# Rotary partners from an exchange of rows in SBUF, in a hybrid attention and state-space layer on eight cores

## The chip, the cores and the metric

The kernel runs on the eight cores of one Trainium2 chip. Each core computes a quarter of the sequence of one of two batch rows, with no talk between the cores. The metric is the device time in microseconds (us) of the slowest core. Each core has TensorE (matrix products, into PSUM), VectorE, ScalarE, GpSimd, SyncE (here only a queue that issues DMAs) and 16 DMA engines; each engine runs its own instructions in order, and they meet at semaphores.

## The reference

One layer: a root-mean-square norm, one input projection to queries, keys, values and the input u of a state-space group, sliding-window attention with rotary positions on the first 16 of 64 dimensions of a head, the state-space group, an output projection, a convolutional feed-forward part and a last norm. What the change touches:

```python
hn = rms_norm(h, ln1_g)
proj = hn @ w_in + b_in
q = proj[..., :512].reshape(b, l, 8, 64)
k = proj[..., 512:640].reshape(b, l, 2, 64)
...
def partial_rotary(x, pos):          # half = 8, ROT_DIM = 16
    x1, x2 = x[..., :half], x[..., half:ROT_DIM]
    out = concat([x1 * cos - x2 * sin, x2 * cos + x1 * sin, x[..., ROT_DIM:]])
```

So a rotated dimension needs its own value and that of its partner, eight dimensions away. The score of a query and a key is a sum over the 64 dimensions, in whatever order they stand, if it is the same for both.

## The kernel before, in words

Activations stand with channels on the 128 partitions. A chunk of 128 query channels holds two heads; there are four chunks of queries (cj 0 to 3) and one of keys (cj 4), then one of values (5) and four of u. The partner of each dimension comes from products too: `win` holds 15 chunks of weights, five of them (10 to 14) the columns of chunks 0 to 4 with partners in each other's place and zeros where nothing is rotated. Each chunk of 512 KB is loaded into one of six buffers `wst` (`wload`, L1613), scaled by the norm's gain into bf16 `winu` (VectorE, L1084) or `winq` (GpSimd, L1508).

The sequence before and in the core's part is cut into eight windows of 1024 positions (`WIN`, in the order 5, 6, 7, 4, 3, 2, 1, 0), each of eight tiles of 128 rows. One list, `PLAN` (from `order()`), gives the order of steps, and each engine walks it and does its share. For tiles 0 to 23 a tile's steps are:

- SP: `xload(t)` (L1606) loads 512 KB of x into one of three buffers `xt`. In the kernel before SP doesn't walk `PLAN`: it issues the loads one after another, each as soon as the norm (`hn`) of the tile three earlier has been made.
- ScalarE: the square of tile n+2 with its row sums (L853), two small steps for the root (L859, L861), the copy of the transposed tile out of PSUM into `hnT` (L871), every second copy of turned u (L897).
- VectorE: the norm of tile n+1 (L1090), the bias step of u (L1106, later L1103), copies of turned u (L1306), the jobs' steps, and a few small steps on the state-space parameters (`arguments`, `matrices`; each waits for the one before).
- TensorE: the transposes of tile n (L546), the products for u of tile n-1 (L557), transposes of u (L565), the jobs' products (L590).

A *job* (`jobs(w)`) projects one chunk of the window before: "r" for a rotary chunk, "v" for values, "t" for the turned values. Only windows 5 (a part), 6 and 7 have jobs: window 5 has five rotary jobs of 128 or 256 columns in tiles 12 to 15, windows 6 and 7 ten each of 512 columns, in tiles 16 to 23 and 24 to 31, in two halves of five, one or two rotary jobs a tile. A rotary job before: TensorE makes 8 products of the chunk into one PSUM bank and 8 of its partner chunk into the next; VectorE (`rope`, L1127) adds the bias and multiplies by the cosine table `rct` into `tA`, and the same for the partner with the sine table `rst` into `tB`; GpSimd adds both into `qT` or `kT` in bf16 (L1529). `tA` and `tB` have two buffers each, the four PSUM banks of jobs are taken in turn and freed by VectorE's steps. After the last job of a half, GpSimd issues the loads of the next half's tables (`table_load`, L1734, L1735), and the next half's first `rope` waits for both.

After tile 31 come the attention tiles (L609 scores, L1157 maxima and so on), 18 steps, with the remaining tiles of u; then the scan, the gated unit, the output projection, and the feed-forward part (its products from 677 us on).

## Time and profile before

| | |
|---|---|
| median of 3 runs | 1156.08 us (1152.61 to 1195.94) |
| span of the profiled execution, slowest core | 1150.2 us |
| spans of the eight cores | 1140.1 to 1150.2 us |
| its own time | not given; the fastest run is 2.4 us above the span, the median 5.9 |
| TensorE, VectorE, ScalarE, GpSimd busy | 79%, 69%, 53%, 37% of the span |

The span runs from the first to the last instruction of a core; a run's time has some microseconds around it. Busy shares are means over stretches with very different limits, so the places below are read stretch by stretch. A row of the chain of waits says what the end waited for at that time; in groups of instructions the last part of a row is the time that the engine sat idle just before them and what ended it.

### The profile page before, as it was taken

The page shows a single profiled execution, that of the slowest core. Times are in us where ns is not written, and L with a number is a line of the kernel's source. Part 1 is how long each engine was busy: PE and PEld are TensorE (multiplying, and loading weights), DVE is VectorE, ACT ScalarE, POOL GpSimd, SP SyncE. Part 2 cuts the span into 40 slices and gives each one's busy share as a digit, 9 for nine tenths or more (in the row PEclk, how much of TensorE's full clock was granted, in tenths as well). Part 3 has the DMA queues.
Part 4 walks back from the last instruction along what each step waited for, and adds up shares of the span by engine and source line. Part 5 has one row for each costly group of instructions (what it writes and reads, how often), then busy time and mean ns, then how long its engine had stood idle before and what let it go on. Part 6 is the DMA issues. An engine that isn't in the chain of part 4 may idle for free.

```text
span 1150.2 us, 19210 instructions; the slowest of 8 cores (1140.1 to 1150.2 us)
## 1 busy us (share of the span) xinstructions
PE 913.4 (79%) x5568; PEld 479.8 (42%) x5568; DVE 796.1 (69%) x1296; ACT 610.0 (53%) x1228; POOL 425.2 (37%) x357
## 2 busy tenths in 40 slices
PE   2599998577776333443797789999999999999997
PEld 1265443244443212231233345555555555544443
DVE  3477767588886869985458878888888888532222
ACT  3674440388885666754544446666666666411111
POOL 1714463366620814552220005565555555200000
PEclk9899999699998556665899989999999999999999
DMA  8942372366690223339306643323323333133332
GB/s 246 301 149 93 129 174 65 74 166 166 172 212 4 51 25 74 74 102 216 123 1 209 210 167 112 110 111 111 110 111 111 110 115 120 61 125 113 110 115 88
DMA packets 52454, 141.89 MB, mean 123 GB/s; under 512 B 14760, under 2 KB 19368, under 8 KB 49136
## 3 DMA queue, kind: packets, MB, share of 16 engines
q1 hardware_dynamic: 45856, 127.81, 34.7%
q0 software_dynamic: 6496, 12.85, 6.6%
q8 instruction: 48, 0.79, 0.3%
q14 instruction: 54, 0.44, 0.2%
HBM read 128.50 MB, written 20.99 MB: 130 GB/s over the span
## 4 chain that ended last, share of the span: by engine, by line
PE 66%; DVE 14%; issue 8%; DMA 6%; SPq 3%; ACT 2%; DVEq 1%; POOL 0%; ACTq 0%; POOLq 0%
PE psum L809 27%; PE psum L835 13%; PE psum L557 6%; PE psum L590 4%; PE psum L768 3%; PE psum L778 2%; DMA xt<-xw 2%; DVE ptb L1287 2%; PE psum L735 2%; PE psum L745 1%; PE psum L565 1%; DMA rst<-ropes 1%; DVE xr L1448 1%; DMA gs<-Zp 1%; SPq L1640 1%
## 5 line engine op out<-in xcount | busy, mean ns | idle before, releaser
L809 PE MATMUL psum<-hn2T,wub 128*128 128x412 bf16 (+1 forms) x1760 | 309.5, 339 | 1.3 <-ACT hn2T L1036 1.3
L809 PEld LDWEIGHTS psum<-hn2T,wub 128*128 128x128 bf16 x1760 | 172.5, 98 | 137.6 <-issue 4.7
L1477 DVE SCALAR_TENSOR_TENSOR accv<-psum,cw_s,accv 128x410 f32<-128x410 f32 (+1 forms) x220 | 140.8, 640 | 54.0 <-ACT accv L1054 54.0
L1591 POOL TENSOR_TENSOR actT<-accg,accv 128x410 bf16<-128x410 f32 (+1 forms) x110 | 116.4, 1058 | 123.6 <-ACT accg L1059 112.9
L835 PE MATMUL psum<-wdb,actT 128*128 128x512 bf16 x704 | 152.1, 379 | 0.0
L557 PE MATMUL psum<-winu,hnT 128*128 128x512 bf16 x512 | 128.4, 397 | 19.6 <-ACT hnT L871 14.3
L1477 DVE SCALAR_TENSOR_TENSOR accg<-psum,cw_s,accg 128x410 f32<-128x410 f32 (+1 forms) x220 | 139.7, 635 | 4.3 <-ACT accg L1054 4.3
L1054 ACT ACTIVATE accv<-psum,cb_s,cw_s 128x410 f32<-128x410 f32 (+1 forms) x110 | 76.5, 695 | 78.5 <-PE psum L809 71.5
L835 PEld LDWEIGHTS psum<-wdb,actT 128*128 128x128 bf16 x704 | 68.9, 98 | 82.9
L1054 ACT ACTIVATE accg<-psum,cb_s,cw_s 128x410 f32<-128x410 f32 (+1 forms) x110 | 76.5, 695 | 28.2 <-PE psum L809 27.6
L590 PE MATMUL psum<-hnT,winq 128*128 128x512 bf16 (+2 forms) x440 | 85.7, 350 | 4.6 <-DVE tA L1127 4.6
L853 ACT ACTIVATE hnb<-xt 128x1024 bf16<-128x1024 f32 x64 | 67.5, 1055 | 35.3 <-DMA xt<-xw 31.2
L1072 ACT ACTIVATE osq<-ob 128x1024 bf16<-128x1024 f32 x16 | 16.9, 1058 | 125.4 <-DVE ob L1494 125.4
L1573 POOL CAST wub<-wus 128x2048 bf16<-128x2048 f32 x22 | 41.6, 1890 | 104.2 <-DMA wus<-wup 103.9
L557 PEld LDWEIGHTS psum<-winu,hnT 128*128 128x128 bf16 x512 | 48.6, 101 | 72.7 <-issue 29.2
L1494 DVE TENSOR_TENSOR ob<-psum,hr 128x512 f32<-128x512 f32 x32 | 22.1, 692 | 76.3 <-PE psum L835 73.5
L878 ACT ACTIVATE pbf<-psum,negm 128x129 bf16<-128x129 f32 x136 | 48.1, 380 | 48.9 <-DVE negm L1157 48.9
L1560 POOL TENSOR_SCALAR diag<-ident_b,dsk_s 128x128 bf16<-128x128 bf16 x32 | 39.1, 1222 | 78.0 <-PE psum L698 77.6
L1529 POOL TENSOR_TENSOR qT<-tA,tB 128x512 bf16<-128x512 f32 (+1 forms) x20 | 43.0, 2201 | 57.1 <-DVE tB L1127 57.1
L1059 ACT ACTIVATE accg<-accg 128x410 f32<-128x410 f32 (+1 forms) x110 | 58.9, 535 | 1.0 <-DVE accg L1477 1.0
L590 PEld LDWEIGHTS psum<-hnT,winq 128*128 128x128 bf16 x440 | 40.0, 98 | 45.9 <-issue 6.0
L768 PE MATMUL psum<-woutb,qT 128*128 128x512 bf16 (+1 forms) x136 | 34.7, 378 | 16.0 <-DVE xr L1448 16.0
(240 smaller groups left out, 1505.5 us busy)
## 6 DMA issues: line engine op xcount, KB each, us to landing
xt<-xw SPq DMA_DIRECT2D x64, 512.0 KB, 5.8
wus<-wup SPq DMA_DIRECT2D x22, 1024.0 KB, 5.8
wds<-wdown SPq DMA_DIRECT2D x22, 512.0 KB, 3.4
hnT<-xc POOLq DMA_DIRECT2D x40, 256.0 KB, 5.2
xr<-xo SPq DMA_DIRECT2D x16, 512.0 KB, 4.3
hs<-xr SPq DMA_DIRECT2D x16, 512.0 KB, 2.7
hr<-hs SPq DMA_DIRECT2D x16, 512.0 KB, 4.2
out<-ob SPq DMA_DIRECT2D x16, 512.0 KB, 2.9
```

The costliest lines, as they stand in the source:

```text
L557: ins = e.matmul(ps[u_bank(t)], h[:, dc, t % 8, :] if t < ND else hx(t)[:, dc * 128:(dc + 1) * 128], winu[:, dc, :], start=(dc == 0), stop ...
L590: ins = e.matmul(o[:, 0:num], winq[:, dc, ch * 128:(ch + 1) * 128], cols(hn, dc), start=(dc == 0), stop=(dc == 7))
L768: ins = e.matmul(ps[4 + 2 * hf][0:r, :], qTt[:, f, t0 + 120:t0 + 120 + r], woutb[:, f, hf * 512:(hf + 1) * 512], start=(f == 0), stop=(f = ...
L809: ins = e.matmul(ps[(2 * k + gv) % 8][:, 0:n + 2], wgt[:, dc, gv * 128:(gv + 1) * 128], hn2T[:, dc, t0:t0 + n + 2], start=(dc == 0), stop= ...
L835: ins = e.matmul(ps[b], actT[:, f, n * 128:(n + 1) * 128], wdb[:, f, hf * 512:(hf + 1) * 512], start=(f == 0), stop=(f == NFC - 1))
L853: e.activation(hnb[s] if t < ND else hnb[0], xt[s], AF.Square, scale=1.0 / 32, accum_out=sst[t % 8][:, 0:1]).then_inc(*up("sq", t))
L878: e.activation(pbf[n % 2][:, h, 0:129], ps[h // 2][:, h % 2 * 256:h % 2 * 256 + 129], AF.Exp, bias=negm[:, h:h + 1], accum_out=rsum[n % 2] ...
L1054: e.activation(acc[k % 3][:, 0:n], ps[(2 * k + gv) % 8][:, 2:n + 2], AF.Identity, bias=cb[:, ch:ch + 1], scale=cw3[:, ch, 2:3]).then_inc(* ...
L1059: e.activation(a, a, AF.Silu).then_inc(*up("silu", k))
L1477: e.scalar_tensor_tensor(a, ps[(2 * k + gv) % 8][:, 1 - i:n + 1 - i], cw3[:, ch, 1 - i:2 - i], a, ALU.mult, ALU.add).then_inc(*up("tap", ( ...
L1529: e.tensor_tensor(dst, a, b, ALU.add).then_inc(*up("rope_add", (w, h, cj)))
L1591: e.tensor_tensor(actT[:, fc, t0:t0 + n], accg[k % 3][:, 0:n], accv[k % 3][:, 0:n], ALU.mult).then_inc(*up("act_out", k))
```

## The change

The partner weights, their loads and their products are left out: `win` has ten chunks, and a rotary job has one group of 8 products. The weight columns of a head are permuted on the host, so that the 16 rotated dimensions stand on every fourth partition, a dimension and its partner four partitions apart (`dims`); the rows of the tables are permuted in the same way, queries and keys alike. A rotary job now goes: ScalarE adds the bias and copies the chunk from PSUM into `qs` (f32, three buffers); SP issues two DMAs within SBUF, one that copies the 16 partitions 4, 12, ... of `qs` to the partitions 0, 8, ... of `qsw` and one the other way (two buffers, whose other rows are zero from the start); VectorE multiplies `qs` by the cosines, waits for the exchange, and multiplies `qsw` by the sines; GpSimd adds as before. SP now walks `PLAN`, so that the loads of x and the exchanges stand in the order of tiles.

```diff
-    WCH = [(ch, i % 6) for i, ch in enumerate((6, 7, 8, 9, 4, 14, 0, 10, 1, 11, 2, 12, 3, 13, 5))]
+    WCH = [(ch, i % 6) for i, ch in enumerate((6, 7, 8, 9, 4, 5, 0, 1, 2, 3))]
...
-            for s, ch in (("rope_a", n), ("rope_b", 6 + n)) if kind == "r" else (("v_out", 5),):
-                b = acc_at[s, (w, h, n) if kind == "r" else (w, h)]
-                o = acc_bank(b)
-                for dc in range(8):
-                    ins = e.matmul(o[:, 0:num], winq[:, dc, ch * 128:(ch + 1) * 128], cols(hn, dc), start=(dc == 0), stop=(dc == 7))
-                ins.then_inc(*up("acc", b))
+            b = acc_at["q_out", (w, h, n)] if kind == "r" else acc_at["v_out", (w, h)]
+            o = acc_bank(b)
+            for dc in range(8):
+                ins = e.matmul(o[:, 0:num], winq[:, dc, n * 128:(n + 1) * 128], cols(hn, dc), start=(dc == 0), stop=(dc == 7))
+            ins.then_inc(*up("acc", b))
...
+        def queries(w, h, cj):
+            i = rope_order.index((w, h, cj))
+            b = acc_at["q_out", (w, h, cj)]
+            num = rope_cols(w, h, cj)[1]
+            if i == 0:
+                e.wait_ge(*at("memo", "k bias"))
+            if i >= 3:
+                e.wait_ge(*at("rope_a", rope_order[i - 3]))
+                e.wait_ge(*at(f"q_swap{(i - 3) % 2}", i - 3))
+            e.wait_ge(*at("acc", b))
+            e.activation(qs[i % 3][:, 0:num], ps[b % 4][:, 0:num], AF.Identity, bias=ball[:, cj:cj + 1]).then_inc(*up("q_out", (w, h, cj)))
...
-            for s, ps_b, dst, bias, tab in (("rope_a", b, tA, ball[:, cj:cj + 1], c_), ("rope_b", b + 1, tB, ball[:, 5 + cj:6 + cj], s_)):
-                e.wait_ge(*at("acc", ps_b))
-                o, x = dst[i % 2][:, 0:num], ps[ps_b % 4][:, 0:num]
...
-                e.scalar_tensor_tensor(o, x, bias, tab, ALU.add, ALU.mult).then_inc(*up(s, (w, h, cj)))
+            o, x, p, r = tA[i % 2][:, 0:num], qs[i % 3][:, 0:num], tB[i % 2][:, 0:num], qsw[i % 2][:, 0:num]
...
+            e.wait_ge(*at("q_out", (w, h, cj)))
+            e.tensor_tensor(o, x, c_, ALU.mult).then_inc(*up("rope_a", (w, h, cj)))
+            e.wait_ge(*at(f"q_swap{i % 2}", i))
+            e.tensor_tensor(p, r, s_, ALU.mult).then_inc(*up("rope_b", (w, h, cj)))
...
+        def swap(w, h, cj):
+            i = rope_order.index((w, h, cj))
+            num = rope_cols(w, h, cj)[1]
+            if i < 2:
+                e.wait_ge(*at("swap_zero", i))
+            else:
+                e.wait_ge(*at("rope_b", rope_order[i - 2]))
+            e.wait_ge(*at("q_out", (w, h, cj)))
+            for a, b in ((0, 4), (4, 0)):
+                e.dma_start(out=qsw[i % 2][a::8, 0:num], in_=qs[i % 3][b::8, 0:num]).then_inc(*up(f"q_swap{i % 2}", i, 16))
+        nxt = 3
+        for step, n in PLAN:
+            if step == "tile":
+                while nxt < min(NT, n + (4 if n < NA else 5)):
+                    if 4 <= nxt < 7:
+                        for i in range(2 * nxt - 4, 2 * nxt - 2):
+                            wload(i)
...
+                    xload(nxt)
+                    nxt += 1
+            if step == "job" and n[1] == "r":
+                swap(n[0], n[2], n[3])
```

On SP, tiles 16 and 17 (the buffer number is in the name, the semaphores that an instruction waits for in brackets). Before, the loads of x stand alone:

```order
L1606 DMA xt_73<-xw 128x1024 [waits hn]
L1606 DMA xt_74<-xw 128x1024 [waits hn]
L1606 DMA xt_75<-xw 128x1024 [waits hn]
```

In the change, with one rotary job in tile 16 and two in tile 17:

```order
L1620 DMA xt_74<-xw 128x1024 [waits hn]
L1645 DMA qsw_95<-qs_93 16x512 [waits rope_b,q_out]
L1645 DMA qsw_95<-qs_93 16x512
L1620 DMA xt_75<-xw 128x1024 [waits hn]
L1645 DMA qsw_94<-qs_91 16x512 [waits rope_b,q_out]
L1645 DMA qsw_94<-qs_91 16x512
L1645 DMA qsw_95<-qs_92 16x512 [waits rope_b,q_out]
L1645 DMA qsw_95<-qs_92 16x512
```

A load of x now stands behind the exchanges of the tile before, and so behind ScalarE's copy and VectorE's sine step of two jobs earlier.

On VectorE, tile 17, before:

```order
L1090 TENSOR_SCALAR hnb_76<-xt_73,sst 128x1024 [waits prep_v,rstd]
L1106 SCALAR_TENSOR_TENSOR ub_79<-bub_s,flags_s,psum 128x32x16 [waits u_acc,z_tp]
L1127 SCALAR_TENSOR_TENSOR tA_87<-psum,ball_s,rct 128x512 [waits rope_in0,rope_in1,rope_add,acc]
L1127 SCALAR_TENSOR_TENSOR tB_89<-psum,ball_s,rst 128x512 [waits acc]
L1127 SCALAR_TENSOR_TENSOR tA_88<-psum,ball_s,rct 128x512 [waits rope_in0,rope_in1,rope_add,acc]
L1127 SCALAR_TENSOR_TENSOR tB_90<-psum,ball_s,rst 128x512 [waits acc]
```

and now:

```order
L1105 TENSOR_SCALAR hnb_76<-xt_73,sst 128x1024 [waits prep_v,rstd]
L1121 SCALAR_TENSOR_TENSOR ub_79<-bub_s,flags_s,psum 128x32x16 [waits u_acc,z_tp]
L1138 TENSOR_TENSOR tA_87<-qs_91,rct 128x512 [waits rope_in0,rope_in1,rope_add,q_out]
L1140 TENSOR_TENSOR tB_89<-qsw_94,rst 128x512 [waits q_swap0]
L1138 TENSOR_TENSOR tA_88<-qs_92,rct 128x512 [waits rope_in0,rope_in1,rope_add,q_out]
L1140 TENSOR_TENSOR tB_90<-qsw_95,rst 128x512 [waits q_swap1]
```

The places are the same; both inputs of the rotary steps are now in SBUF, and the second waits for the exchange of its own job.

On ScalarE, tile 17, in the change; the last two rows are the new ones, and the square of the next tile stands behind them:

```order
L854 ACTIVATE hnb_77,sst<-xt_74 128x1024 [waits x_in1,hn_tp,u_out]
L860 ACTIVATE sst<-sst,scalars 128x1 [waits sq]
L862 ACTIVATE sst<-sst 128x1 [waits ln]
L872 ACTIVATE hnT_72<-psum 128x8x128 [waits hn_tp,u_acc]
L912 ACTIVATE Zo<-psum 128x8x128 [waits z_tp]
L884 ACTIVATE qs_91<-psum,ball_s 128x512 [waits rope_a,q_swap1,acc]
L884 ACTIVATE qs_92<-psum,ball_s 128x512 [waits rope_a,q_swap0,acc]
```

## Rows read from the trace of the kernel before

**Rows 1.** The page's head: the span of the profiled execution.
```profile
span 1150.2 us, 19210 instructions; the slowest of 8 cores (1140.1 to 1150.2 us)
```

**Rows 2.** Busy time by stretch (us; x instructions), granted clock, DMA share, GB/s.
```profile
0.00:62.00 62.00, 27.50 (x160) 13.79 (x160) 26.64 (x28) 30.41 (x61) 24.36 (x17) 0.94 0.88 267
62.00:89.00 27.00, 26.12 (x240) 17.41 (x241) 18.76 (x40) 21.03 (x42) 5.03 (x7) 1.00 0.45 147
89.00:142.00 53.00, 53.00 (x319) 26.95 (x317) 39.89 (x48) 23.28 (x45) 23.63 (x11) 1.00 0.33 110
...
151.00:213.00 62.00, 48.41 (x248) 22.43 (x248) 48.48 (x75) 8.67 (x24) 28.24 (x17) 0.97 0.38 90
```

**Rows 3.** The chain that ended last, 0 to 400 us: start, length, what.
```profile
115.71 6.91 PE psum L590 x32
...
171.83 7.71 DMA rst<-ropes
...
216.29 7.60 DMA hnT<-xc
```

**Rows 4.** ScalarE's timeline, 0 to 62 us: the squares of tiles 8, 9 and 11.
```profile
49.02 1.06 ACT L853 ACTIVATE hnb<-xt 128x1024 bf16<-128x1024 f32 x1 [2.97 <-DMA xt<-xw]
...
51.66 1.05 ACT L853 ACTIVATE hnb<-xt 128x1024 bf16<-128x1024 f32 x1
...
59.17 1.06 ACT L853 ACTIVATE hnb<-xt 128x1024 bf16<-128x1024 f32 x1 [1.78 <-DMA xt<-xw]
```

**Rows 5.** Groups by line and shape: 60 to 213 us, then ScalarE over the span.
```profile
L590 PE MATMUL psum<-hnT,winq 128*128 128x512 bf16 x352 | 78.9, 379 | 4.6 <-DVE tA L1127 4.6
...
L1529 POOL TENSOR_TENSOR qT<-tA,tB 128x512 bf16<-128x512 f32 x16 | 40.1, 2558 | 49.4 <-DVE tB L1127 49.4
...
L1127 DVE SCALAR_TENSOR_TENSOR tA<-psum,ball_s,rct 128x512 f32<-128x512 f32 x20 | 15.0, 748 | 18.8 <-PE psum L590 8.5 <-DMA rst<-ropes 7.2 <-POOL qT L1529 1.5
...
L982 ACT ACTIVATE Zp<-psum 128x514 f32<-128x514 f32 x16 | 9.5, 599 | 27.7 <-PE psum L698 27.7
```

**Rows 6.** VectorE's timeline: start, length, operation, idle before.
```profile
89.21 0.75 DVE L1127 SCALAR_TENSOR_TENSOR tA<-psum,ball_s,rct 128x512 f32<-128x512 f32 x1 [1.56 <-DMA rst<-ropes]
...
152.88 0.74 DVE L1127 SCALAR_TENSOR_TENSOR tB<-psum,ball_s,rst 128x512 f32<-128x512 f32 x1
...
183.95 2.28 DVE L1242 TENSOR_TENSOR bt<-bs_s,p_cimS 128x512 f32<-128x512 f32 x1
...
187.13 0.69 DVE L1245 TENSOR_TENSOR bt<-bs_s,p_creN 128x512 f32<-128x512 f32 x1
```

**Rows 7.** GpSimd's timeline, 60 to 240 us.
```profile
85.11 0.56 POOL L1734 DMA_DIRECT2D rct<-ropec  x1
...
142.22 2.50 POOL L1529 TENSOR_TENSOR kT<-tA,tB 128x512 bf16<-128x512 f32 x1 [4.87 <-DVE tB L1127]
...
152.46 2.49 POOL L1529 TENSOR_TENSOR qT<-tA,tB 128x512 bf16<-128x512 f32 x1 [4.72 <-DVE tB L1127]
154.53 0.57 POOL L1518 DMA_DIRECT2D hnT<-xc  x1
...
181.33 4.86 POOL L1529 TENSOR_TENSOR qT<-tA,tB 128x512 bf16<-128x512 f32 x2 [8.41 <-DVE tB L1127]
```

**Rows 8.** DMA issues: KB each, us to landing; the last row from 60 to 213 us.
```profile
ident_b<-identb SPq DMA_DIRECT2D x1, 32.0 KB, 1.9
...
TT<-Kt SPq DMA_DIRECT2D x1, 32.0 KB, 3.3
...
p_lre<-lre SPq DMA_DIRECT2D x1, 16.0 KB, 7.3
...
xt<-xw SPq DMA_DIRECT2D x23, 512.0 KB, 4.2
```

More of the change, by code:

```diff
@@ L64 @@
 lnf_in down fin fin_sq fin_std fin_rstd fin_out out_w0 out_w1""".split()
-PH_A = ("bias_q w_vec w_pool sq ln rstd hn hn_tp hnT u_acc u_out z_tp z_act z_vec z_edge acc rope_a rope_b rope_add v_out v_tiles "
+PH_A = ("bias_q w_vec w_pool sq ln rstd hn hn_tp hnT u_acc u_out z_tp z_act z_vec z_edge acc q_out q_swap0 q_swap1 swap_zero rope_a rope_b rope_add v_out v_tiles "
         "prep_v prep_a lb_b lb_a lb_x lb_tp lb pw_keep score sel sinkc neg expo rden pT pt0 pt1 pv att att_sq "
@@ L165, in build_program @@
     acol = f32("acol", 18)
-    ball = f32("ball_s", 11)
+    ball = f32("ball_s", 6)
     bub = f32("bub_s", 512)
@@ L216, in build_program @@
     tB = [f32(f"tB{i}", 512) for i in range(2)]
+    qs = [f32(f"qs{i}", 512) for i in range(3)]
+    qsw = [f32(f"qsw{i}", 512) for i in range(2)]
     R_END = top[0]
@@ L1272, in weight_quarter @@
             e.tensor_tensor(v4(X1), *lb_factors(n, 0), ALU.mult).then_inc(*up("lb_a", n))
+        for i in range(2):
+            e.memset(qsw[i], 0.0).then_inc(*up("swap_zero", i))
         weight(6, 0)
@@ L1317, in dve @@
                 e.wait_ge(*end("consts2"))
-                for i in (4, 9):
-                    e.tensor_scalar(ball[:, i:i + 1], ball[:, i:i + 1], 0.125, None, ALU.mult).then_inc(*up("memo", ("k bias", i)))
+                e.tensor_scalar(ball[:, 4:5], ball[:, 4:5], 0.125, None, ALU.mult).then_inc(*up("memo", "k bias"))
             if step_ == "params":
@@ L1621, in sp @@
             e.dma_start(out=dst, in_=src).then_inc(*up("consts2", "all", 16))
-        for t in range(3, NT):
-            if 4 <= t < 10:
-                for i in range(2 * t - 4, min(2 * t - 2, 15)):
-                    wload(i)
-            if t == 10:
-                for dst, src in SSM_IN:
-                    e.dma_start(out=dst, in_=src).then_inc(*up("consts2", "all", 16))
-            xload(t)
+        def swap(w, h, cj):
[15 more added lines that the diff above has]
+                            wload(i)
+                    if nxt == 10:
+                        for dst, src in SSM_IN:
+                            e.dma_start(out=dst, in_=src).then_inc(*up("consts2", "all", 16))
+                    xload(nxt)
+                    nxt += 1
+            if step == "job" and n[1] == "r":
+                swap(n[0], n[2], n[3])
+        assert nxt == NT
         for s in PH_A:
```

60 lines of the change are left out of this document (24 added, 36 removed).

## The prediction, made before the changed kernel ran

> **What bounds the kernel now.** I read the chain of waits first, then the table by stretches, then the timelines of VectorE and GpSimd. The change touches only the first 213 us of a span of 1150.2 [rows 1]. The chain of waits goes through the projections there and leaves them on VectorE: at 213 the first attention tile is scored, and the load of hnT that ends the stretch is issued at 216.3, behind GpSimd's work for VectorE [rows 3]. What follows has no changed instruction, so what VectorE gains or loses by 213 is what the span gains or loses. Four stretches have four different limits [rows 2]:
> - 0 to 62: the transfers. DMA share 0.88, TensorE idle over half the time. ScalarE's square of x waits for xt [rows 4].
> - 62 to 89 (window 5's five rotary jobs, small ones) and 89 to 142 (window 6's ten jobs of 512 columns): TensorE, busy 26.1 of 27 and 53.0 of 53 us, with VectorE at 39.9 of 53.
> - 151 to 213 (window 7's ten jobs): VectorE and GpSimd in turns, with a wait of 7.71 us for the sine table [rows 3]. TensorE is busy 48.4 of 62, but it is ahead.
>
> **The loading stretch.** Five loads of wst of 512 KB and five scalings by GpSimd go. The loads after tile 6's x are left out, so x of tiles 8 to 11 stands behind x alone. At the stretch's 267 GB/s [rows 2] one load is 1.96 us, so five are at most 9.8; the least is what tile 9's square would gain if only one waited load came earlier. I take it by tiles: without the two loads ahead of it, tile 8's x lands some 3.9 sooner than its square's 49.02 [rows 4], but ScalarE still has tile 7's square and root and tile 5's hnT in front of it, so the square starts at 46.1. From there ScalarE's own cadence decides, 51.66 - 49.02 = 2.64 us a tile [rows 4]. Tile 11's square comes at 46.1 + 3 x 2.64 = 54.0 in place of 59.17: **-5**, bounds -3 and -9.8. The scalings were hidden behind the loads and cost nothing; the cover is the loads themselves.
>
> **What every rotary job becomes.** Before: 16 products, two VectorE operations from PSUM (0.748 us each), GpSimd's sum (2.558 us) [rows 5]. After: 8 products, one copy with bias on ScalarE into SBUF, two DMAs of 32 KB or less on SP's queue, VectorE's multiply by the cosine, a wait for the exchange, its multiply by the sine, the same sum. 8 products of 512 columns take 1.73 us, by the chain's 32 in 6.91 [rows 3]. Twenty such groups go: 34.5 us of TensorE, 17.3 in each of windows 6 and 7, and, by columns (256 and four times 128), 2.6 in window 5. ScalarE's copy is 0.6 us, by the one of 514 f32 columns from PSUM [rows 5]; 25 of them lie beside TensorE's products, in an engine busy 23.3 of 53 us [rows 2]. If ScalarE were the later one, the copies would cost 12 us in windows 6 and 7; it isn't, since 1.25 copies a tile still leave it at some 30 of 53.
>
> Two new costs matter.
>
> **First, the exchange.** The nearest rows are a 32 KB load into an idle ring, 1.9 us from issue, a 32 KB SBUF-to-SBUF put at the end of a burst, 3.3, and a small load behind tile loads, 7.3 [rows 8]. I take 1.9 and 0.9 for the two issues, 2.8 us from the copy's end: x is issued before the products of its tile, and takes 4.2, so the ring is mostly empty when the exchange comes. Ends 1.9 and 7.3. The Trainium skill ("DMA: Bandwidth & Descriptors", Anatomy of one DMA) fits a DMA as about 2.0 us plus bytes over 436 GB/s, an estimate of 2.1 us for 32 KB; by it the exposed waits below would be some 0.2 us longer each, so 2 us in the sum. The row of the idle ring is 1.9, so it nearly agrees.
> VectorE stands in that wait, and behind it stand the norm of the next tile, which TensorE's transposes need, and the bias step that frees u's bank. It is hidden where TensorE is ahead of VectorE, exposed where VectorE has caught up. In window 5 it has: the jobs are small, every tile has one or two, and TensorE's next transposes wait for the norm behind the job. In tile 12 VectorE comes to the job when its small product has just been copied and waits the whole 2.8; in tiles 13 and 14 v's step, the edge and the parameters (some 2.2 us) lie between, which leaves 0.5 and 0.7; in tile 15 two jobs come at once, and it is 2.5: **+6.5**, bounds 0 and +18 (4 x 4.5 more). Also x: its load now stands on SP behind the exchange, which costs nothing while a tile takes over 4.3 us (exchange issue, 4.2 landing, square and norm: 8.6 for two tiles).
>
> **Second, the port.** VectorE's operation on two SBUF operands waits for GpSimd's sum: bt at 183.95 took 2.28 us beside the sums of 181.33, the same form at 187.13 took 0.69 alone [rows 6, 7]. The old rotary steps from PSUM are not held up: tB at 152.88 took 0.74 in the middle of the sum of 152.46 [rows 6, 7]. The sum's hold is 2.07 us, from 152.46 to the load of hnT that GpSimd issues behind it at 154.53 [rows 7]. The change turns 50 operations of the free kind into 50 of the held kind. The Trainium skill ("SBUF — State Buffer", Who interferes with whom) says the same of two SBUF inputs, and that the loser blocks for the whole instruction; with the whole 2.56 instead of 2.07 the locks below would be 5 us dearer.
>
> **Window 6 by its parts** (first cosine step at 89.21, last sum at 142.22 [rows 6, 7], 53.0 us). VectorE's 39.9 less 20 x 0.748 is 25.0 us of other work, which already holds three such waits. Added: 20 multiplies x 0.69 = 13.8; four more held steps x 2.15 (hold and start) = 8.6 (after each of seven jobs the next norm, parameter step or cosine step is held; three of the seven are in the 25.0); three exposed exchanges, in tiles 19, 22 and 23, whose norm was held in the tile before: from a norm's end the transposes (0.5), u's products (1.7), the job's (1.7), the copy (0.9 with its signal) and the exchange (2.8) are 7.6, and with v's or z's transposes ahead up to 8.1, while VectorE's own steps bring it back after some 7.5, 6.4 and 7.1, so 0.6 + 1.5 + 1.0 = 3.1; the table's reload in the middle, 4.1 from GpSimd's sum's end to use (85.11 to 89.21 [rows 6, 7]) and the sum itself (2.5), 6.6, less the 4.9 of work that VectorE does meanwhile (v 2.51, norm 0.76 [rows 5], u, z and a parameter step about 1.6), 1.7; gaps 1.1. Sum 25.0 + 13.8 + 8.6 + 3.1 + 1.7 + 1.1 = 53.3: **+0.3**. TensorE needs 53.0 - 17.3 = 35.7 and is no longer the limit: its 17.3 us are lost to the new turn-taking of VectorE and GpSimd. Bounds: -17.3 (neither cost exposed) and +13.5 (three exposed waits 4.5 longer).
>
> **Window 7.** The exchange is hidden: TensorE is ahead, and two buffers of qsw are enough with 7.8 us between jobs. Where two jobs follow each other, the second cosine step is now held: after job 0 and job 1 of the first half, 2 x 2.15 less the 1.5 that VectorE waited there for GpSimd anyway [rows 5], and after the pair in tile 28, 2.1: **+4.9**. The table's wait stays, as it follows the sum. Bounds 0 and +15.
>
> **Sum**: -5 + 6.5 + 0.3 + 4.9 = +6.7 us, a span of 1156.9. The two swap_zero memsets and the missing one-column scaling are in the first microseconds and under 0.3. The profiled execution's own time is not stated; the fastest run, 1152.61, is 2.4 above the span and the median, 1156.08, is 5.9 above it. I add 6.7 to the median: **1163 us**.
>
> **Rivals.**
> - *The exchange lands late* (slower). For: small loads behind tile loads took 7.3 [rows 8], and x is issued right behind the exchange of the tile before. Against: 110 GB/s in that stretch [rows 2]. There are nine exposed exchanges (four tiles of window 5, five single jobs of window 6). At 5.8 us from the copy instead of 2.8 each costs 3 more: 1163 + 27 = 1190. It is over 2% slower (1179.2) from 4.6 us on. Chance 0.18.
> - *No turn-taking* (faster). If VectorE's multiplies slip in before GpSimd takes the port, the held steps of windows 6 and 7 go: 1163 - 8.6 - 4.9 = 1149.5. If the exchanges are hidden as well, TensorE's 17.3 of window 6 come in and window 5 costs nothing: 1163 - 0.3 - 17.3 - 4.9 - 6.5 = 1134. For: VectorE's steps of one job stand back to back, GpSimd's sum has to find a gap. Against: the held bt of 183.95 [rows 6]. Chance 0.16, a quarter of it under 1133.
> - *The clock falls.* TensorE gets idle gaps in windows 6 and 7. In the stretch 0 to 62, busy 44%, the mean granted clock was 0.94 (the 2.4 GHz level for most of it), in 62 to 142 it was 1.00 [rows 2]. With TensorE busy at 36 of 53 I expect little. At the 1.2 GHz level u's products of a tile take 1.73 longer, in half of 16 tiles 14 us: 1177. Chance 0.06. The Trainium skill ("TensorE: Matmul & The Clock Gate", What's actually happening) has the clock at 1.2 GHz after idle time; the trace agrees only weakly, by the 0.94.
> - My forecast, a near balance: 0.60, from 1150 to 1176.
>
> **Range and chances.** About 2% is what a measurement of this kernel can tell from no change, 23 us. From 1142 to 1186, which leaves out the last part of the fast case and the later half of the slow one, about 0.18 together. Faster 0.06 (a quarter of the fast case and a little of what I haven't named), same 0.78, slower 0.16 (most of the late exchange, some of the clock).
>
> **What would show it.** The ring: tile 11's square near 54, and the first multiply of window 5 near 68. The exchange: landing 1.9 to 2.5 us, and VectorE's wait for qsw 10 to 15 us in all. The port: multiplies of 0.69 alone and near 2.7 beside a sum, and their mean near 1.2. TensorE with idle time between 89 and 145 of over 10 us where it had none. The last sum of window 6 near 144, of window 7 near 212. I am wrong if the mean multiply stays 0.7, if qsw's waits pass 30 us, or if the stretch after 213 (moved) changes its length.

## The result, and the profile after

The changed kernel took **1161.9 us** (median of 5 runs, 1158.29 to 1164.44); the kernel before, on the same chip, 1155.73 (median of 5, 1152.61 to 1195.94). The ratio is 1.0064, 95% interval 1.0044 to 1.0084: 0.6% slower, more than the runs scatter and less than 2%. On a second chip both were run again: 1160.30 and 1152.69, ratio 1.0063 (1.0037 to 1.0089). In some executions one die runs at a lower clock and some per cent longer, and the 1195.94 counts as one of them; the ratios leave these out, the medians do not.

The profiled execution of the changed kernel has a span of 1160.3 us, 10.1 above [rows 1], more than the 6.2 of the medians; the pair of profiles on the second chip has 1157.5 and 1150.9, so 6.6. A single pair of profiles is good to some 3 us here.

So that no single core decides, I cut each core's trace at the same instructions and took means over the eight cores:

| mean of the 8 cores, us | before | after | before, 2nd chip | after, 2nd chip | difference, 2nd chip |
|---|---|---|---|---|---|
| square of tile 11 | 58.3 | 55.3 | 58.6 | 53.9 | -4.7 |
| first rotary step of VectorE (window 5) | 71.1 | 69.8 | 71.5 | 68.4 | -3.1 |
| window 5, from there to window 6's first step | 17.3 | 23.9 | 17.7 | 23.8 | +6.1 |
| window 6, from there to its last sum on GpSimd | 52.9 | 55.0 | 52.5 | 54.6 | +2.1 |
| window 7, from there to its last sum | 62.0 | 65.6 | 62.4 | 65.2 | +2.8 |
| from there to the end | 942.7 | 942.0 | 942.6 | 942.6 | 0.0 |

The table by stretches of the slowest core (core 5) answers to [rows 2]; the columns are the stretch, its length, busy time and instructions of TensorE, weight loads, VectorE, ScalarE and GpSimd, the granted clock, DMA share and GB/s. The last two stretches are windows 6 and 7, here later by some 6 and 7 us.

```profile
0.00:62.00 62.00, 30.22 (x171) 15.72 (x172) 24.21 (x30) 30.85 (x61) 14.15 (x12) 0.92 0.84 229
62.00:89.00 27.00, 21.08 (x182) 13.15 (x181) 15.58 (x34) 20.38 (x43) 3.67 (x4) 1.00 0.33 103
95.00:149.00 54.00, 41.47 (x232) 20.21 (x230) 41.74 (x48) 25.74 (x47) 24.16 (x11) 0.91 0.31 93
158.00:223.00 65.00, 39.52 (x180) 17.19 (x178) 49.83 (x73) 16.07 (x33) 29.33 (x17) 0.83 0.50 112
```

TensorE now idles 12.5 us of window 6's 54, where it was busy throughout, and its granted clock is 0.91 there and 0.83 in window 7 (of 2.4 GHz, so a part of each stretch at the 1.2 GHz level), where it was 1.00 and 0.97. VectorE's share hardly moved. What stands on the path instead is told by the chain that ended last, of the same core from 60 to 232 us (start, length, what):

```profile
71.63 0.48 ACT qs L884
72.19 0.60 SPq L1645
72.83 1.76 DMA qsw<-qs
...
86.72 2.90 DMA qsw<-qs
...
91.14 4.13 DMA rst<-ropes
...
109.68 1.73 PE psum L559 x8
...
114.98 1.79 DMA qsw<-qs
...
133.12 3.14 PE psum L559 x8
...
145.02 3.22 DMA qsw<-qs
...
158.51 6.65 DMA qsw<-qs
...
183.17 6.80 DMA rst<-ropes
```

In window 6 the chain ran through 32 products in one piece [rows 3]; now it passes through exchanges: copy, issue on SP, landing, VectorE. The eight products of u take 1.73 us at 109.68, at the 2.4 GHz level, and 3.14 at 133.12, behind a wait of 6.4 us for the norm, much of it at 1.2 GHz. I come back to that under the clock. The groups by line and shape, 60 to 230 us, give VectorE's two steps and ScalarE's copy:

```profile
L1140 DVE TENSOR_TENSOR tB<-qsw,rst 128x512 f32<-128x512 f32 x20 | 20.8, 1040 | 10.5 <-DMA qsw<-qs 10.5
L1138 DVE TENSOR_TENSOR tA<-qs,rct 128x512 f32<-128x512 f32 x20 | 13.7, 687 | 17.0 <-DMA rst<-ropes 13.7 <-ACT qs L884 1.8 <-DVE pwr L1271 0.8
...
L884 ACT ACTIVATE qs<-psum,ball_s 128x512 f32<-128x512 f32 x20 | 13.7, 686 | 32.9 <-PE psum L591 26.6 <-DMA qsw<-qs 3.4 <-DVE tA L1138 2.8
```

The DMA issues of the same core, over the span (KB each, median us from issue to landing):

```profile
qsw<-qs SPq DMA_DIRECT2D x40, 32.0 KB, 2.0
```

On this core the cosine step takes 0.69 us in every case, the sine step 1.04 on the mean: a few of them are held beside a sum. With the small ones of window 5 VectorE waits 16.4 us for exchanges on this core (10.5 + 3.9 + 2.0).

### The profile page after: what moved, and what is told of

Its sections match the earlier page's. It is cut to its first block, busy times and chain, and to the rows that moved or that the text cites. A ratio compares the mean times of both kernels' runs of the same rounds, so it can differ in the third digit from the quotient of the medians.

```text
span 1160.3 us, 18979 instructions; the slowest of 8 cores (1153.0 to 1160.3 us)
## 1 busy us (share of the span) xinstructions
PE 888.2 (77%) x5368; PEld 464.9 (40%) x5368; DVE 797.3 (69%) x1297; ACT 623.8 (54%) x1253; POOL 416.4 (36%) x352
## 4 chain that ended last, share of the span: by engine, by line
PE 59%; DVE 17%; issue 9%; DMA 7%; ACT 4%; SPq 3%; DVEq 1%; POOL 1%; ACTq 0%; POOLq 0%
PE psum L810 26%; PE psum L836 13%; PE psum L559 4%; PE psum L769 3%; PE psum L779 2%; DMA xt<-xw 2%; DVE ptb L1302 2%; PE psum L736 2%; DMA qsw<-qs 1%; ACT hnb L854 1%; DMA rst<-ropes 1%; PE psum L746 1%; DVE tB L1140 1%; PE psum L567 1%; DMA gs<-Zp 1%
## 5 line engine op out<-in xcount | busy, mean ns | idle before, releaser
L559 PE MATMUL psum<-winu,hnT 128*128 128x512 bf16 x512 | 136.5, 415 | 25.5 <-ACT hnT L872 12.1
L854 ACT ACTIVATE hnb<-xt 128x1024 bf16<-128x1024 f32 x64 | 67.4, 1053 | 50.8 <-DMA xt<-xw 44.5
L1543 POOL TENSOR_TENSOR qT<-tA,tB 128x512 bf16<-128x512 f32 (+1 forms) x20 | 44.8, 2242 | 64.8 <-DVE tB L1140 64.8
L591 PE MATMUL psum<-hnT,winq 128*128 128x512 bf16 (+2 forms) x240 | 50.7, 362 | 0.0
L548 PE MATMUL psum<-ident_b,hnb 128*128 128x128 bf16 x192 | 16.5, 236 | 39.0 <-DVE hnb L1105 37.2
```

The costliest lines, as they stand in the source:

```text
L559: ins = e.matmul(ps[u_bank(t)], h[:, dc, t % 8, :] if t < ND else hx(t)[:, dc * 128:(dc + 1) * 128], winu[:, dc, :], start=(dc == 0), stop ...
L591: ins = e.matmul(o[:, 0:num], winq[:, dc, n * 128:(n + 1) * 128], cols(hn, dc), start=(dc == 0), stop=(dc == 7))
L854: e.activation(hnb[s] if t < ND else hnb[0], xt[s], AF.Square, scale=1.0 / 32, accum_out=sst[t % 8][:, 0:1]).then_inc(*up("sq", t))
L1543: e.tensor_tensor(dst, a, b, ALU.add).then_inc(*up("rope_add", (w, h, cj)))
```

## The experiments

Each row is one kernel, timed beside the kernel before on its own chip; stages are means over eight cores as above. The stages of the kernel before stand for one chip, the second; between chips they move by some tenths.

| kernel | ratio to before (95% interval) | first rotary step | window 5 | window 6 | window 7 | rest |
|---|---|---|---|---|---|---|
| before, again | 0.9998 (0.9982 to 1.0013) | 71.5 | 17.7 | 52.5 | 62.4 | 942.6 |
| load_only | 0.9960 (0.9946 to 0.9974) | 67.3 | 17.5 | 52.7 | 62.3 | 941.9 |
| psum_both | 0.9893 (0.9867 to 0.9919) | 67.1 | 17.3 | 49.5 | 60.0 | 940.1 |
| no_exchange | 0.9949 (0.9929 to 0.9969) | 67.6 | 17.3 | 51.4 | 61.4 | 942.3 |
| after, again | 1.0063 (1.0037 to 1.0089) | 68.4 | 23.8 | 54.6 | 65.2 | 942.6 |
| x_first | 1.0223 (1.0194 to 1.0253) | 67.6 | 30.6 | 66.1 | 64.9 | 943.1 |
| late_sine | 1.0020 (0.9991 to 1.0050) | 67.4 | 23.5 | 50.7 | 65.2 | 941.8 |
| warm | 1.0041 (1.0015 to 1.0067) | 66.8 | 23.5 | 53.2 | 64.8 | 941.9 |
| sine_first | 0.9975 (0.9959 to 0.9992) | 67.2 | 22.0 | 49.1 | 62.4 | 940.1 |
| sine_first_x | 0.9918 (0.9892 to 0.9944) | 68.0 | 21.2 | 42.2 | 63.4 | 940.6 |
| sine_first_t | 0.9896 (0.9842 to 0.9950) | 67.1 | 17.8 | 47.4 | 62.3 | 940.8 |
| sine_first_warm | 0.9946 (0.9932 to 0.9960) | 67.3 | 17.1 | 51.9 | 61.8 | 940.2 |

In the four sine_first kernels the sine step stands ahead of the cosine step, and the stages are counted from the cosine step; from the sine step their window 6 is 0.7 us longer and their window 5 some 0.3 shorter.

The first three experiments take the change apart: each adds one part to the one before, and the changed kernel adds the last. By the ratios the parts are -4.6 us for the loads, -7.7 for the products, +6.5 for copy and SBUF operands and +13.1 for the exchange, together +7.3.

**The loads alone.** The kernel before without the partner weights' loads and scalings.

```diff
-        for s, ch in (("rope_a", n), ("rope_b", 6 + n)) if kind == "r" ...
+        for s, ch in (("rope_a", n), ("rope_b", n)) if kind == "r" ...
-    WCH = ... (6, 7, 8, 9, 4, 14, 0, 10, 1, 11, 2, 12, 3, 13, 5)
+    WCH = ... (6, 7, 8, 9, 4, 5, 0, 1, 2, 3)
```

> The kernel before without the five loads of the partners' weights and their scalings; the partner products use the part's own weights, so the same 16 products a job run, and the partner values in the output are left out. If the loading term of the prediction is right (-5), the first multiply of window 5 comes some 5 us earlier on the mean of the cores and so does the end: about 1151 against 1156. If it is the term that was mis-sized, because the tile loop of the first 62 us waits for its own chain (TensorE at a low clock, the bias step, the norm) and not for the ring, only 1 to 2 us come: 1154 to 1155. Windows 6 and 7 keep their lengths in both.

Measured: 0.9960, so -4.6 us, nearly all of it ahead of the first rotary step (-4.2, against a profile on another chip). The reading that only 1 to 2 us come falls; the forecast's term of -5 holds. The first profile of the changed kernel had shown only -1.3 there, its second -3.1. Before that second run I had written that, if the late first step was scatter, the ratio would fall to some 2 to 5 us; the step did come earlier (68.4), and the ratio stayed at 1.0063.

**Half of the products.** The changed kernel without copy and exchange; both VectorE steps read the bank.

```diff
-            e.tensor_tensor(o, x, c_, ALU.mult)...   # from qs
-            e.wait_ge(*at(f"q_swap{i % 2}", i))
-            e.tensor_tensor(p, r, s_, ALU.mult)...   # from qsw
+            for s, dst, tab in (("rope_a", tA, c_), ("rope_b", tB, s_)):
+                e.scalar_tensor_tensor(dst, ps[b % 4], bias, tab, ALU.add, ALU.mult)...
```

> The changed kernel without copy and exchange: each rotary job has its 8 products, and both of VectorE's steps read the same bank of PSUM with the bias in them, as before the change; the partner values in the output are left out. Against load_only it differs by the missing products alone. Theory A (VectorE's own work and its table wait are the next limit right behind TensorE's 53 us of window 6): window 6 shortens by 5 to 8 us, window 5 by 1 to 2, window 7 by nothing; about 1145. Theory B (the removed products come in whole in window 6): 17 us and about 1136. Theory C (the gaps cost TensorE its clock, so the relief is eaten without any exchange): window 6 about as before, 1151 or more, with a granted clock under 0.95 between 89 and 142 and u products of over 3 us.

Measured: 0.9893, 7.7 us under load_only. Window 6 gives 3.2 of the 17.3 us of products that it lost, window 7 2.2; 1.8 stand in the part behind, which is the same code, and are scatter or come from a better start that I can't name. Theory B falls; A had the mechanism with too much gain; of C the lower clock is there, but not a window 6 as long as before; it eats a part of the relief, as the chain below shows. Window 6 of core 3, from the first step on, in the table by stretches:

```profile
84.00:134.00 50.00, 40.66 (x233) 20.46 (x232) 41.93 (x48) 23.04 (x45) 23.24 (x12) 0.90 0.34 112
```

VectorE is busy 41.9 of 50 us, TensorE 40.7, though by the forecast's count 35.7 would do at full clock (the granted clock fell to 0.90). Neither is the limit throughout: the chain of window 6 passes through 26.5 us of TensorE's products and 19.3 of VectorE's steps on this core, and through some 12 and 25.5 on four of the others. In VectorE's timeline of the same core one sees one reason why it gains so little. Between two norms it stands held behind GpSimd's sums, in parameter steps that the change doesn't touch:

```profile
91.73 0.74 DVE L1128 SCALAR_TENSOR_TENSOR tB<-psum,ball_s,rst 128x512 f32<-128x512 f32 x1
92.39 3.72 DVE L1182 TENSOR_SCALAR p_ki<-p_th 128x32 int32<-128x32 f32 x1
96.22 0.19 DVE L1183 SCALAR_TENSOR_TENSOR p_th<-p_ki,p_th 128x32 f32<-128x32 int32 x1
96.52 0.18 DVE L1184 TENSOR_SCALAR p_th<-p_th 128x32 f32<-128x32 f32 x1
97.23 0.75 DVE L1091 TENSOR_SCALAR hnb<-xt,sst 128x1024 bf16<-128x1024 f32 x1 [0.53 <-DVE p_th L1184]
```

The step at 92.39 works on 32 columns and takes 3.72 us, across two sums; its neighbours take 0.2. The norm behind it releases TensorE's transposes, which waited 4.3 us for it. The other reason is what TensorE does next, in the chain of the same core:

```profile
99.25 3.41 PE psum L559 x8
...
107.72 1.73 PE psum L559 x8
```

The same eight products of u take twice as long behind that wait, at the 1.2 GHz level. Over the chain of window 6, all of TensorE's groups together take 4.8 us more than at 2.4 GHz on this core, 3.2 on the mean of the eight; that is an upper bound of what the full clock would give back.

**Copy and SBUF operands.** The changed kernel whose sine step reads the copied rows themselves.

```diff
-            ... r = ..., qsw[i % 2][:, 0:num]
+            ... r = ..., qs[i % 3][:, 0:num]
-            e.wait_ge(*at(f"q_swap{i % 2}", i))
```

> The changed kernel with ScalarE's copy and both VectorE multiplies from SBUF, but no exchange: the sine step reads the copied rows themselves, so the partner values are left out. Against psum_both it differs by the copy and by VectorE's operand form alone. If turn-taking of VectorE and GpSimd is the price that the prediction gave (8.6 + 4.9 us of held steps), this takes some 10 us more than psum_both, nearly all in windows 6 and 7: about 1155. Against the changed kernel, the exchange alone: the waits for qsw were 16 us, of which some 6.5 in window 5 and half of the rest count, so 7 to 10 us less than 1162: 1152 to 1155. If instead the port costs nothing, it takes what psum_both takes.

Measured: 0.9949, 6.5 us over psum_both: 1.9 in window 6, 1.4 in window 7 and 0.5 ahead of them, and again some 2 in the part behind, which is the same code. So the port is a cost, but in windows 6 and 7, where the expected 10 should stand, it is 3.3. VectorE's groups of core 3, 67 to 200 us, of psum_both:

```profile
L1128 DVE SCALAR_TENSOR_TENSOR tB<-psum,ball_s,rst 128x512 f32<-128x512 f32 (+2 forms) x25 | 16.7, 667 | 0.0
```

The same view of no_exchange:

```profile
L1138 DVE TENSOR_TENSOR tB<-qs,rst 128x512 f32<-128x512 f32 (+2 forms) x25 | 22.4, 896 | 0.0
L1137 DVE TENSOR_TENSOR tA<-qs,rct 128x512 f32<-128x512 f32 (+2 forms) x25 | 15.6, 624 | 16.2 <-ACT qs L883 7.6 <-DMA rst<-ropes 7.1 <-DVE pwr L1269 0.8
```

On this core only the sine steps got longer (+5.7 in all), and no cosine step was held; on three other cores one cosine step was (up to 1.8 us for 0.69). Counting, on all cores, VectorE's SBUF steps that took 0.8 us or more longer than their form alone: window 6 has 4.0 of them before (7.6 us too long in all) and 6.0 after (10.9), window 7 has 3.8 (4.9) and 6.0 (9.0).

**The exchange** is then what lies between no_exchange and the changed kernel: 1.0063 against 0.9949, 13.1 us by the runs (measured on two chips, each against its own kernel before); by stages +0.9 ahead of window 5, +6.5 in it, +3.2 in window 6 and +3.8 in window 7.

**x ahead of the exchange.** The changed kernel with every load of x issued one tile earlier on SP's queue.

```diff
-                while nxt < min(NT, n + (4 if n < NA else 5)):
+                while nxt < min(NT, n + 5):
```

> The changed kernel with each load of x issued one tile step earlier on SP's queue, ahead of the exchanges of its tile and not behind them. Nothing else differs. Theory A: VectorE's wait for the exchange is what window 5 costs (+6.6), x is early enough; the time stays within 2 us of the changed kernel, and the exchange may land later behind x, +1 to +3. Theory B: a good part of window 5 is that x stands behind exchanges on SP and ScalarE's square waits for it (2.7 us in window 5 of one core); then 2 to 4 us come back.

Measured: 1.0223, 18 us slower than the changed kernel: both theories missed. The interval, 1.0194 to 1.0253, has the 2% in it. Three timelines of core 3 show it, ScalarE's copies, SP's queue, VectorE's steps:

```profile
100.33 0.69 ACT L884 ACTIVATE qs<-psum,ball_s 128x512 f32<-128x512 f32 x1 [0.69 <-PE psum L591]
102.06 0.69 ACT L884 ACTIVATE qs<-psum,ball_s 128x512 f32<-128x512 f32 x1 [1.04 <-PE psum L591]
...
103.49 0.33 SPq L1620 DMA_DIRECT2D xt<-xw  x1
103.98 2.35 SPq L1645 DMA_DIRECT2D qsw<-qs  x4
...
102.66 0.75 DVE L1105 TENSOR_SCALAR hnb<-xt,sst 128x1024 bf16<-128x1024 f32 x1 [0.18 <-DVE p_th L1215]
103.99 0.69 DVE L1138 TENSOR_TENSOR tA<-qs,rct 128x512 f32<-128x512 f32 x1
108.32 0.69 DVE L1140 TENSOR_TENSOR tB<-qsw,rst 128x512 f32<-128x512 f32 x1 [3.65 <-DMA qsw<-qs]
```

The copy of 100.33 was done at 101.02, but x's load stands in front on SP and waits until VectorE's norm of 102.66 has freed its buffer; the exchange is issued 3.0 us late. Then it follows 512 KB of x: its median landing over the run is 2.8 us on the slowest core, not the changed kernel's 1.9 to 2.0. VectorE's waits for qsw between 60 and 150 us are 25.6 us on this core against 11.0. So this kernel shows what the rival "the exchange lands late" costs, mostly by a late issue; it lies just over the 2% that the prediction named.

**The sine step later.** The changed kernel with each sine step put off behind the next tile's norm and u's bias step.

```diff
+            sines()
+            late.append((i, p, r, s_, (w, h, cj)))
...
             if step_ == "u":
                 u_out(n)
+                sines()
```

> The changed kernel, with VectorE's sine step of a job put off until behind the next tile's norm and u's bias step (or behind the cosine step of a second job), so that its exchange has that time to land; only at the four ends of a table and at the last job does VectorE still stand in the wait. Same instructions, same DMAs. If the exchange costs the changed kernel what no_exchange says (ratio 1.0063 against 0.9949, 11 points of a thousand, some 13 us), most of it comes back: waits for qsw from 16 to under 6 us, a ratio of 0.996 to 0.999. Rival: putting the sine step off puts GpSimd's sum off as well and it then lies on the norms and parameter steps, so half or less comes back: 1.001 to 1.004.

Measured: 1.0020, so some 5 us of the 13 come back, in the rival's range. The intervals of the two ratios just touch (0.9991 to 1.0050, and 1.0037 to 1.0089), so the 5 is rough. Of these 3.9 are in window 6 (54.6 to 50.7, a little more than the exchange had cost there), the rest ahead of window 5. Window 5 keeps its 23.5 although VectorE no longer waits for most exchanges. The chain of core 4 shows what is next:

```profile
67.90 0.60 SPq L1656
68.55 0.59 SPq L1656
69.13 0.45 issue
69.59 0.06 issue
69.66 3.68 DMA xt<-xw
73.53 1.16 ACT hnb L854 x2
...
76.17 0.37 ACT qs L884
76.54 0.36 issue
76.90 3.19 PE psum L559 x7
```

The load of x is issued behind the exchange (1.2 us for its two DMAs), lands 3.7 us later, ScalarE's square waits for it and the next copy of a job behind the square. The seven products of 76.90 take 3.19 us, again at the low clock. So by this chain window 5 has two costs side by side, and taking one away leaves the other. In window 7 the time went to another wait: with two buffers of tA, VectorE's cosine step now waits 6.2 us in 3 places for GpSimd's sum.

**The clock.** The changed kernel with spare products of TensorE while it waits for the norm in window 6.

```diff
             o = tp_bank(("hnT", t))
+            if t >= 16:
+                for _ in range(8):
+                    e.matmul(ps[4 + tp_at["hnT", t] % 2], winu[:, 0, 0:128], winu[:, 1, :], start=True, stop=True)
             e.wait_ge(*at("hn", t))
```

> The changed kernel, with eight spare products of 512 columns by TensorE at each tile of window 6 (tiles 16 to 23), while it waits for the norm; their result is overwritten by the transposes. They fill TensorE's idle time and nothing else. If the lower clock of window 6 (granted 0.90 in place of 1.00, two u products of 2.8 to 3.4 us and not 1.9 in the profile of after_again) costs the changed kernel a noticeable part of its time, window 6 gets 2 to 4 us shorter at a granted clock over 0.97. If it costs nothing, since VectorE sets the pace, window 6 stays at 54.6 or grows by up to 3, as the spare products (1.7 us a tile) delay transposes where TensorE was behind.

Measured: 1.0041 against 1.0063 for the changed kernel; the intervals overlap. Window 6 is 1.4 us shorter on the mean of the cores. Core 3 of the changed kernel (second chip) in the table by stretches:

```profile
92.00:146.00 54.00, 39.09 (x223) 19.20 (x221) 42.55 (x49) 25.30 (x49) 24.95 (x12) 0.91 0.28 90
```

The same of warm, over a stretch as long:

```profile
90.00:144.00 54.00, 47.59 (x270) 23.36 (x268) 40.88 (x46) 25.98 (x49) 25.76 (x13) 0.97 0.28 90
```

TensorE is busy 8.5 us more and the stretch is not longer, so most of those were idle microseconds; the clock rose to 0.97. By the times alone nothing is shown, and the 1.4 us is not what the lower clock costs, since the spare products have a price of their own: two groups of them, 3.5 us, lie on the chain of window 6 on every core.

The chains of the eight cores give the cost. I took each of TensorE's groups on the chain of window 6, less what it takes at 2.4 GHz (1.73 us for eight products of 512 columns, 0.45 for eight transposes). In the second profile of the changed kernel this excess goes from 1.6 us (core 3, window 6 53.4 us long) to 4.9 (core 5, 56.2), in the first from 1.6 (core 3, 52.8) to 6.1 (core 2, 58.2). In both, over the eight cores, window 6 grows by 1.0 us for each us of excess (correlation 0.96 and 0.97). The means are 3.1 and 3.7 us; the kernel before has 0.2, warm 1.1. So an estimate of what the low clock costs window 6 is some 3 us. In window 7 the excess is 2.7 to 2.8 us against 0.5 to 0.6 before; what of it would come back was not tried.

**The exchange behind VectorE.** VectorE makes both products from PSUM with the bias in them, the sine table's rows stand at their source rows, SP exchanges rows of the sine product, and GpSimd waits for the exchange and adds.

```diff
+            for s, dst, tab in (("rope_b", tB, s_), ("rope_a", tA, c_)):
+                e.scalar_tensor_tensor(o, x, ball[:, cj:cj + 1], tab, ALU.add, ALU.mult)...
...
+                e.dma_start(out=tw[i % 3][a::8, 0:num], in_=tB[i % 3][b::8, 0:num])...
...
+                e.wait_ge(*at(f"q_swap{r % 3}", r))
                 e.tensor_tensor(dst, a, b, ALU.add)
```

> A version with the exchange behind VectorE: VectorE makes both products from PSUM with the bias in them (the sine table's rows stand at the source rows), SP exchanges rows of the sine product, and GpSimd, not VectorE, waits for the exchange and adds. No copy on ScalarE. The table loads are issued ahead of the sum. The whole output is computed. Theory: VectorE is neither held by the port nor behind the exchange, and GpSimd has idle time in windows 5 and 6, so it should take what psum_both takes in windows 5 and 6, and in window 7 up to 5 us less by the earlier table: 1138 to 1147. Rival: in window 7 GpSimd's sum is the limit (2.56 us a job and 2.8 to 6.6 of exchange in front of it with three buffers), so window 7 grows by some 5: 1150 to 1155.

Measured: 0.9975, 10 us better than the changed kernel. That is the rival's time, but not its place: window 7 keeps 62.4, and it is window 5 that still takes 22.0. ScalarE's waits of core 3 from 60 to 95 us name it (what waited, for what, us in total, times, longest):

```profile
ACT hnb L851 <- DMA xt<-xw: 11.9, 5, 4.4
```

SP stood waiting for VectorE's sine products (19.0 us of the 35), with the load of x behind them. So x goes ahead, the edit of x_first, which here holds nobody in VectorE up:

> sine_first with the loads of x issued one tile step earlier, as in x_first. There SP stood 19 us between 60 and 95 waiting for VectorE's sine products with x's load behind it, and ScalarE's squares waited 11.9 us for x. If that is why window 5 took 22.0 us instead of 17.3, it falls to 17.5 to 18.5 and window 6 by another 1 to 2: a ratio of 0.991 to 0.994 to before. If the exchange's own landing sets it, nothing changes: 0.9975.

Measured: 0.9918 (0.9892 to 0.9944), 0.8% faster than the kernel before. The ratio is in the expected range, its places are not: window 5 fell only to 21.2 us, where 17.5 to 18.5 was expected, and window 6 fell by 6.9 to 42.2, where 1 to 2 was. VectorE's waits of the same core and stretch:

```profile
DVE tB L1126 <- DMA rst<-ropes: 7.6, 1, 7.6
```

GpSimd issued window 6's first table only behind the sum of the job before, for whose exchange it waited. In sine_first_t that sum comes behind the table's issue.

```diff
+                if r + 1 < len(rope_order) and rope_order[r + 1] in NEXT:
+                    continue
```

> sine_first_x, with the sum ahead of a table's last job put off behind the issue of the next table, so that GpSimd issues the table as soon as VectorE's last product of the old one is made and does not stand in the wait for an exchange before. In sine_first_x VectorE waited 7.6 us for window 6's first table. That should fall to some 3.5: window 5 from 21.2 to 17 to 18, windows 6 and 7 as they were or 1 less; a ratio of 0.987 to 0.989 to before. Rival: the work that was waiting there only moves into window 6, where VectorE is the limit, and 1 us or less is left: 0.991.

Measured: window 5 fell from 21.2 to 17.8, and window 6 rose from 42.2 to 47.4: the last sum of window 6 comes at 132.3 us instead of 131.4. The rival was right, the time was only moved. The ratio, 0.9896 (0.9842 to 0.9950), cannot be told from sine_first_x's.

> sine_first_t, with the eight spare products of 512 columns a tile in window 6 that warm has. In warm they shortened window 6 of the changed kernel by 1.4 us (ratio 1.0041 for 1.0063). If the clock (granted 0.93 to 0.96 here between 85 and 132) still costs as much where VectorE no longer stands in the wait for the exchange, window 6 falls from 47.4 to 46 and the ratio is 0.988 to 0.990. If VectorE alone sets the pace, or TensorE is busy enough (39 of 47 us) that the spare products delay it, window 6 grows by 1 to 4 us: 0.990 to 0.994.

Measured: 0.9946, 0.5% above sine_first_t's 0.9896, with intervals that overlap a little; window 6 shows it (51.9 for 47.4). The same spare products that cost the changed kernel nothing in sum cost 4.5 us here. The table by stretches for 85 to 139 us of core 3, of sine_first_t (whose window 6 ends at 129 us):

```profile
85.00:139.00 54.00, 42.03 (x238) 20.20 (x237) 41.51 (x51) 25.71 (x51) 28.23 (x18) 0.92 0.45 131
```

The same stretch of sine_first_warm:

```profile
85.00:139.00 54.00, 54.00 (x328) 27.56 (x327) 41.13 (x51) 26.92 (x53) 26.37 (x15) 1.00 0.34 108
```

TensorE at 54.0 of 54 and clock 1.00 is the limit again, as in the kernel before [rows 2]. Idle time of TensorE behind a norm is not free to fill when the norm, once it comes, finds the spare work in front of it.

## Why the prediction came out, step by step

The time was 1163 forecast and 1161.9 measured, the cause a near balance with the sign right. Of its terms three held and two didn't, with opposite signs, and inside window 6 two more errors met. That the time came within 1.1 us is luck in part; a range of 44 us would have held each of these errors alone.

- **The loading stretch, -5.** Held: -4.6 by load_only's runs; at the first rotary step -4.2 for load_only, and for the changed kernel -3.1 in the second pair of profiles but only -1.3 in the first. Tile 11's square was forecast near 54 and came at 53.9 (55.3 in the first profile).
- **Window 5, +6.5.** Held in size: +6.1 to +6.6, and no_exchange gives all of it (6.5) to the exchange. The exchange itself was as taken, 1.8 us from issue to landing in most places, 1.76 at 72.83 in the chain. VectorE's waits in the window (2.0, 1.2, 0.9 and 1.8 us on core 5) make 5.9. What failed is the sentence that x behind the exchange costs nothing: it costs nothing only as long as VectorE stands in the wait; late_sine took the wait away and the window stayed.
- **Window 6, +0.3.** Measured +2.1, and its working is where the prediction was wrong. It says that TensorE's 17.3 us are lost to the new turn-taking, with four more held steps at 2.15 us, 8.6 in all. There are 2.0 more, for 3.3 us (1.65 each; a held step took 2.46 us for 0.69), and psum_both, with no such step added, had already lost 14.1 of the 17.3. The term that was too small is the way through the window without any of it, put at 25.0 us of VectorE's other work and 2.8 for the table and gaps, 27.8: in psum_both the window is 49.5 us long with 15 us of rotary steps in it, so 34.5, or 6.7 more. A part of that is the low clock on the chain, for which the forecast had a rival and no term. The three exposed exchanges were put at 3.1 us and cost 3.2, and on most cores they are three (waits of 5 to 6 us in all). With the measured terms the sum is 34.5 + 13.8 + 3.3 + 3.2 = 54.8, beside 54.6.
- **Window 7, +4.9.** Measured +2.8 to +3.6, by another mechanism than the one named. The step "the exchange is hidden" failed: it costs 3.8 there. The chain's 6.65 us at 158.51 shows where: window 7's first pair of exchanges is issued while the tables and GpSimd's four loads of hnT, 1 MB, are in flight. Of the held steps, 2.2 more at 4.1 us, most lie where VectorE waits for GpSimd anyway: copy and SBUF operands together cost 1.4 there, and half the products gave 2.2 back, for which no term stood.
- **After 213, unchanged.** Held: 942.6 and 942.6 us.
- **Signs given beforehand.** TensorE idle over 10 us in window 6: yes (12.5). Waits for qsw 10 to 15 us: a little over, 16.4 on core 5. Window 6's last sum near 144: late, 148.7 on the first chip's mean and 146.8 on the second's; window 7's near 212: 214.3 and 212.0. Mean of the multiplies near 1.2: it was 0.86, the clearest sign that the port was over-charged.

On the port the Trainium skill ("SBUF — State Buffer", Who interferes with whom) says that a VectorE instruction with two SBUF inputs contends with a GpSimd instruction that reads SBUF, and of VectorE's two-port modes that whoever issues first has the shared pair for the whole instruction. The trace agrees for the two SBUF inputs here (2.46 us for 0.69), and the question was only who is first. VectorE's timeline of core 5 and GpSimd's beside it:

```profile
165.26 0.69 DVE L1140 TENSOR_TENSOR tB<-qsw,rst 128x512 f32<-128x512 f32 x1 [5.05 <-DMA qsw<-qs]
165.87 0.68 DVE L1138 TENSOR_TENSOR tA<-qs,rct 128x512 f32<-128x512 f32 x1
166.47 2.46 DVE L1140 TENSOR_TENSOR tB<-qsw,rst 128x512 f32<-128x512 f32 x1
...
166.11 2.79 POOL L1543 TENSOR_TENSOR qT<-tA,tB 128x512 bf16<-128x512 f32 x1 [3.40 <-DVE tB L1140]
```

The sum is released when the sine step of 165.26 ends, and by then VectorE's next step, the cosine at 165.87, is already in. It takes 0.68 us; the sum, 2.79 instead of 2.5 us long, waits for it, and only the step after, the sine at 166.47, is held (2.46). The prediction charged the very next step in window 6 and the second cosine step in window 7.

Of the **rivals**, the late exchange is real as a mechanism (6.65 us at window 7's start; x_first makes it the rule, at 1.0223), but the changed kernel's order on SP keeps it away elsewhere. *No turn-taking* is refuted as a whole, and its price was wrong as well: with neither exchange nor port, window 6 gains 3.2 and not 17.3. *The clock* fell as it said, to 0.91 and 0.83, and cost more than the nothing that the sum had for it and less than the rival's 14 us: an estimated 3 us in window 6, by the chains. Window 7's clock wasn't tried by itself.

What stays open: why the part behind window 7, the same code, is 2 us shorter in psum_both, sine_first and their like than in the others (940.1 to 940.8 against 941.8 to 943.1; in the sine_first kernels 1.0 of it lies between the last sum and the first exponentials of the attention, 6.2 us instead of 7.2); and whether sine_first_t beats sine_first_x at all.

## What to carry to other kernels

A stage whose limit is one engine gives back only the distance to the next one, and that is best read by leaving the work out and timing it, not by adding busy times: waits of the second engine that were hidden come back, and the first engine, idle in between, may go on at a lower clock. If a DMA has to go between two engines' steps, place it where the engine with idle time waits for it: the same exchange cost 13 us in front of VectorE, and in front of GpSimd sine_first_x and sine_first_t (0.9918, 0.9896) are within 3 us of psum_both (0.9893), which has no exchange. The rest of their gain is that they read PSUM, without the 6.5 us of copy and port. And what shares an in-order queue with it (here x's loads on SP) belongs to its price, in both directions.

## What the runs showed of the hardware

- A 32 KB exchange between partitions of SBUF (two DMAs of 16 rows of 2 KB) took 1.1 us to issue on SP and landed in 1.8 to 2.0 us, median. Behind other transfers it took 2.8 (behind one 512 KB load) and 6.65 (with GpSimd's 1.5 MB of tables and hnT in flight). The Trainium skill ("DMA: Bandwidth & Descriptors", Anatomy of one DMA) fits a DMA that GpSimd issues by about 2.0 us plus bytes over 436 GB/s. Carried over to these, which SP issues, as the prediction did, that is an estimate of 2.1 for 32 KB: the undisturbed ones agree within 0.3, and the 6.65 is 4.5 above it.
- ScalarE's copy with a bias out of PSUM, 512 f32 columns, took 0.69 us where the plain copy of 514 had taken 0.60 [rows 5].
- Of back-to-back steps of VectorE with two SBUF inputs, one more (0.68 us) went ahead of GpSimd's released sum, and then the sum went (2.79 us for 2.50); the step after took 2.46 us for 0.69.
- A VectorE step of 32 columns was held across two sums: 3.72 us.
- Behind a wait of TensorE of 4.3 us and eight transposes, its next eight products took 3.41 us for 1.73, at the 1.2 GHz level. Window 6 of the changed kernel was 1.0 us longer, from core to core, for each us that such products added to its chain, 3.1 to 3.7 us on the mean.
